# mLSTM features in three blocks of 128 partitions instead of four of 96, and a fourth weight place that is freed earlier in the second layer

### Which function is being tuned?

```python
uc = jax.nn.silu(ml_conv(u, conv_w, conv_b))          # u: 384 features = 4 heads of 96
q = jnp.einsum('blhd,hde->bhle', uch, w_q)             # per head, 96 x 96
k = jnp.einsum('blhd,hde->bhle', uch, w_k) * (ML_D ** -0.5)
v = jnp.einsum('blhd,hde->bhle', uh, w_v)
...
return (hn + skip * uc) * jax.nn.silu(z)               # z: 384 features, elementwise
...
x = x + g1x * (jnp.concatenate([mla_x, ml_x, na_x], axis=-1) @ w_out)
```

### What was edited?

Four things are rewritten together. First, u, its convolution, the gate and the mLSTM output lie as three blocks of 128 partitions (`ML_C`). A head then covers parts of one or two blocks (`BLOCKS`), so q, k and v are sums of six products in place of four; the weights of q, k and v are laid out in six blocks, with zero rows where a head does not reach, which POOL clears and eighteen small loads fill. Second, the output sum takes eight products of 128 rows, and `w_out` comes in two pieces of 2 MB, not three smaller ones. Third, in the second layer the rows for the experts go into `XG` tiles and not into `WORK`, so the fourth place only waits for the transposes; the third gathered tile (`e = 3`), which takes an `XG` place that now holds such rows, waits for the second matmul gather. Fourth, six second matrices are loaded at the head of that stage, not four.

```diff
-        return [0, half, 1, half + 1]
-    return [e - half, e] if e >= half + 2 else []
+        return [0, half, 1, half + 1, 2, half + 2]
+    return [e - half, e] if e >= half + 3 else []
...
-        out += [("wo_mla", l), ("wo_ml", l), ("wo_na", l)]
+        out += [("wo_a", l), ("wo_b", l)]
...
-        s += [("pu", l, h) for h in range(ML_H)]
+        s += [("pu", l, c) for c in range(ML_C)]
...
-        s += [("pP", l, "C", 3), ("cols", l), ("nan", l, 2), ("conv", l, 3)] + ([("iota", l)] if l == 0 else [])
+        s += [("pP", l, "C", 3), ("cols", l), ("nan", l, 2)] + ([("iota", l)] if l == 0 else [])
...
-        s += [("mqk", l, 0), ("nT", l, 0), ("pz", l, 2), ("mqk", l, 1), ("nT", l, 1), ("pz", l, 3)]
+        s += [("mqk", l, 0), ("nT", l, 0), ("pz", l, 2), ("mqk", l, 1), ("nT", l, 1)]
...
+BLOCKS = [(0, 0), (1, 0), (1, 1), (2, 1), (2, 2), (3, 2)]
+def blocks_of(h):
+    return [(i, c) for i, (hh, c) in enumerate(BLOCKS) if hh == h]
...
+        def h2_row(l, t):
+            return XS[:, t, :] if l < DEPTH - 1 else XG[t - 2]
...
+                    sp.wait_ge(small_zero, p[1] + 1)
                     for w, name in ((wq, "ml_w_q"), (wk, "ml_w_k"), (wv, "ml_w_v")):
-                        sp.dma_start(w, a[name][p[1]].rearrange("h d e -> d h e")).then_inc(small_loaded, 16)
+                        rows = a[name][p[1]].rearrange("h d e -> (h d) e")
+                        for bl, (h, c) in enumerate(BLOCKS):
+                            r0, r1 = max(ML_D * h, P * c), min(ML_D * (h + 1), P * (c + 1))
+                            sp.dma_start(w[r0 - P * c:r1 - P * c, bl, :], rows[r0:r1, :]).then_inc(small_loaded, 16)
...
                 elif home[i] == SLOTS:
-                    sp.wait_ge(h2_stored, 16 * sum(len(tiles_q(m)) for m in range(DEPTH)))
-                    sp.wait_ge(*full_of(("xT", DEPTH - 1, DIRECT - 1, 1)))
+                    sp.wait_ge(*full_of(("hT", DEPTH - 1, 2, 1, 3)))
...
                 if k == "gates":
                     if l == 0:
+                        link(pool.memset(WVT[:, :], 0.0))
+                    else:
+                        pool.wait_ge(*full_of(("y", l - 1, len(rounds(l - 1)) - 1, 1)))
+                    pool.memset(W2R[:, 0:1152], 0.0).then_inc(small_zero, 1)
...
-                    if e >= DIRECT + 3:
-                        pool.wait_ge(*full_of(("xT", l, e - 3, 1)))
+                    if e >= 3:
+                        pool.wait_ge(*full_of(("xT", l, max(e - 3, DIRECT - 1), 1)))
...
-                        ins = pe.matmul(bank_of(s)[0:ML_D, b0:TOK], w[:, kk, s[2] * ML_D:(s[2] + 1) * ML_D],
+                        ins = pe.matmul(bank_of(s)[:, b0:TOK], w[:, kk, s[2] * P:(s[2] + 1) * P],
                                         HT[:, kk, b0:TOK], start=kk == 0, stop=kk == KD - 1)
...
-                    terms = [(MLAT, wm, i) for i in range(3)] + [(MLT, wl, i) for i in range(4)] + [
-                        (NAT, wn, i) for i in range(2)]
+                    terms = [(MLAT, i) for i in range(3)] + [(MLT, i) for i in range(ML_C)] + [(NAT, i) for i in range(2)]
```

More of the change, by code:

```diff
@@ L256, in make_schedule @@
             s += [late[i], turn(late[i - 1])]
-        s += [turn(late[n - 1])] + [("mlT", l, h) for h in range(ML_H)]
+        s += [turn(late[n - 1])] + [("mlT", l, c) for c in range(ML_C)]
         prep = []
@@ L402, in build @@
             add(st)
-            for p in ("wo_mla", "wo_ml", "wo_na"):
+            for p in ("wo_a", "wo_b"):
                 last_job_of_piece[(p, l)] = st
@@ L467, in build @@
         M = sb("BRANCH", 9984)
[L469 to L472, removed]
+        UT = view(M, 0, ML_C, TOK)
+        MQ = view(M, 0, ML_H, TOK, parts=ML_D)
+        ZS = view(M, 2048, ML_C, TOK)
+        UC = view(M, 4096, ML_C, TOK)
         MK = view(M, 6144, ML_H, TOK, parts=ML_D)
@@ L553, in build @@
         RW = view(RWT, 0, KD, N_E)
+        WVT = sb("WVT", 6 * ML_D)
         GATE = sb("GATE", T * N_E)
@@ L768, in spread_sum @@
             return ST[:, 240 + 4 * (h % 2):244 + 4 * (h % 2)]
+        def h2_row(l, t):
+            return XS[:, t, :] if l < DEPTH - 1 else XG[t - 2]
         def conv_tmp(s):
-            return WORK[0:ML_D, 512 * (s[2] % 2):512 * (s[2] % 2) + TOK]
+            return WORK[:, 512 * (s[2] % 2):512 * (s[2] % 2) + TOK]
         def ssq_cols(s):
@@ L930, in _ @@
                                  w_in[:, :, c:c + n]).then_inc(done, 16)
[L931 to L939, removed]
+                elif k in ("wo_a", "wo_b"):
+                    r = 512 * (k == "wo_b")
+                    sp.dma_start(dst.rearrange("p (k n) -> p k n", k=4),
+                                 a["w_out"][l][r:r + 512, :].rearrange("(k p) n -> p k n", p=P)).then_inc(done, 16)
                 else:
@@ L1524, in _ @@
                     if t == 0:
-                        for h in range(ML_H):
-                            pe.wait_ge(*free_of(("pu", l, h)))
+                        for c in range(ML_C):
+                            pe.wait_ge(*free_of(("pu", l, c)))
                     wv = small_views(l)[2]
                     for h in range(ML_H):
-                        ins = pe.matmul(bank_of(s)[:, h * ML_D:(h + 1) * ML_D], UT[:, h, t * P:(t + 1) * P],
-                                        wv[:, h, :], start=True, stop=True)
+                        bl = blocks_of(h)
+                        for i, c in bl:
+                            ins = pe.matmul(bank_of(s)[:, h * ML_D:(h + 1) * ML_D], UT[:, c, t * P:(t + 1) * P],
+                                            wv[:, i, :], start=i == bl[0][0], stop=i == bl[-1][0])
                     ins.then_inc(full_of(s)[0], 1)
@@ L1534, in _ @@
                     wq, wk = small_views(l)[0:2]
-                    pe.wait_ge(uc_ready, conv_n[("conv", l, h)])
+                    bl = blocks_of(h)
+                    pe.wait_ge(uc_ready, conv_n[("conv", l, bl[-1][1])])
                     open_bank(s + ("q",))
-                    pe.matmul(bank_of(s + ("q",))[0:ML_D, c0:TOK], wq[:, h, :], UC[:, h, c0:TOK], start=True,
-                              stop=True).then_inc(full_of(s + ("q",))[0], 1)
+                    for i, c in bl:
+                        ins = pe.matmul(bank_of(s + ("q",))[0:ML_D, c0:TOK], wq[:, i, :], UC[:, c, c0:TOK],
+                                        start=i == bl[0][0], stop=i == bl[-1][0])
+                    ins.then_inc(full_of(s + ("q",))[0], 1)
                     open_bank(s + ("k",))
-                    pe.matmul(bank_of(s + ("k",))[0:ML_D, :], wk[:, h, :], UC[:, h, :], start=True,
-                              stop=True).then_inc(full_of(s + ("k",))[0], 1)
+                    for i, c in bl:
+                        ins = pe.matmul(bank_of(s + ("k",))[0:ML_D, :], wk[:, i, :], UC[:, c, :],
+                                        start=i == bl[0][0], stop=i == bl[-1][0])
+                    ins.then_inc(full_of(s + ("k",))[0], 1)
                 elif k == "mst":
@@ L1758, in _ @@
                             for t in tq:
-                                ins = pe.matmul(bank_of(s + (i,))[:, c * P:(c + 1) * P], XS[:, t, o:o + P], SEND[r][t],
+                                ins = pe.matmul(bank_of(s + (i,))[:, c * P:(c + 1) * P], h2_row(l, t)[:, o:o + P], SEND[r][t],
                                                 start=t == tq[0], stop=t == tq[-1])
@@ L2010, in _ @@
                     q = 24 * l
-                    b, w0, w1, w2 = (c96(q + 8 + h), c96(q + 12 + h), c96(q + 16 + h), c96(q + 20 + h))
+                    b, w0, w1, w2 = [c3(q + o + h) for o in (8, 12, 12 + ML_C, 12 + 2 * ML_C)]
                     u2 = UT[:, h, :].rearrange("p (s t) -> p s t", s=2)
```

65 lines of the change are left out of this document (34 added, 31 removed).

### Where does the old version spend its time?

One profiled execution on the slowest core, in us unless ns is written; L12 is line 12 of the kernel. 1 busy time (PEld: TensorE's weight loads), 2 busy tenths in 40 slices (PEclk: granted clock), 3 DMA queues, 4 the chain that ended last, 5 costly groups with the idle time before them and its releaser, 6 DMA issues.

```text
span 1146.6 us, 12445 instructions
## 1 busy us (share of the span) xinstructions
PE 974.9 (85%) x4417; PEld 537.2 (47%) x4417; DVE 451.5 (39%) x1149; ACT 272.4 (24%) x645; POOL 168.8 (15%) x204
## 2 busy tenths in 40 slices
PE   2799989979799995999999918998999698668872
PEld 0355444645476443755454404745655463433320
DVE  0305653667864245112121252266467732311103
ACT  0301213435443103021111111121436321111100
POOL 3350110201100001211212016002012000102000
PEclk8899989989999997999999968999899899889987
DMA  8962212577300009358888741522485033389973
GB/s 266 325 162 70 78 69 74 187 254 275 93 1 1 0 3 394 109 195 328 318 319 316 256 168 37 178 74 73 147 281 161 1 147 129 129 345 415 417 320 141
DMA packets 68442, 208.11 MB, mean 182 GB/s; under 512 B 10163, under 2 KB 18599, under 8 KB 59164
## 3 DMA queue, kind: packets, MB, share of 16 engines
q1 hardware_dynamic: 56416, 181.51, 42.9%
q0 software_dynamic: 9040, 16.25, 4.8%
q10 hardware_dynamic: 2924, 9.53, 2.2%
HBM read 199.99 MB, written 18.69 MB: 191 GB/s over the span
## 4 chain that ended last, share of the span: by engine, by line
PE 73%; DVE 12%; issue 5%; DMA 4%; POOL 2%; ACT 2%; ACTq 1%; SPq 0%; DVEq 0%; POOLq 0%
PE bank L1783 15%; PE bank L1701 8%; PE bank L1501 8%; PE bank L1489 8%; PE bank L1807 7%; PE bank L1411 7%; PE bank L1642 3%; PE bank L1575 3%; PE bank L1458 3%; POOL ST L1044 2%; PE bank L1553 2%; PE bank L1663 2%; PE bank L1759 2%; DMA BRANCH<-in_w_mod 1%; PE bank L1561 1%
## 5 line engine op out<-in xcount | busy, mean ns | idle before, releaser
L1783 PE MATMUL bank<-RINGW,NA 128*128 128x512 f32 (+1 forms) x448 | 176.9, 625 | 25.6 <-issue 23.2
L1783 PEld LDWEIGHTS bank<-RINGW,NA 128*128 128x128 f32 (+1 forms) x448 | 69.1, 174 | 126.4 <-issue 126.4
L1044 POOL TENSOR_TENSOR ST<-ST,RT 128x1 f32<-128x1 f32 (+4 forms) x46 | 51.4, 1117 | 502.3 <-DVE ST L1911 233.8
L1501 PE MATMUL bank<-RINGW,H 128*128 128x512 f32 (+4 forms) x384 | 119.0, 470 | 0.0
L2398 DVE SCALAR_TENSOR_TENSOR BRANCH<-BRANCH,bank 128x256 f32<-128x256 f32 x24 | 10.1, 421 | 237.9 <-ACT BRANCH L1355 237.9
L1489 PE MATMUL bank<-H,RINGW 128*96 128x512 f32 (+1 forms) x256 | 98.6, 543 | 4.0 <-ACT H L1158 2.7
L1701 PE MATMUL bank<-RINGW,H 128*128 128x512 f32 (+1 forms) x216 | 93.6, 593 | 0.0
L1501 PEld LDWEIGHTS bank<-RINGW,H 128*128 128x128 f32 x384 | 68.7, 190 | 49.4 <-issue 45.6
L1489 PEld LDWEIGHTS bank<-H,RINGW 128*96 128x96 f32 x256 | 41.6, 165 | 56.7 <-issue 51.9
L1701 PEld LDWEIGHTS bank<-RINGW,H 128*128 128x128 f32 (+1 forms) x216 | 40.6, 190 | 50.1 <-issue 50.0
L1411 PE MATMUL bank<-IDENT,WORK 128*128 128x128 f32 (+1 forms) x244 | 34.7, 291 | 34.3 <-DVE WORK L1913 33.2
(11 more groups left out here) (280 smaller groups left out, 1414.0 us busy)
## 6 DMA issues: line engine op xcount, KB each, us to landing
RINGW<-in_moe_w SPq DMA_DIRECT2D x56, 1024.0 KB, 11.3
RINGW<-in_w_mod SPq DMA_DIRECT2D x23, 2048.0 KB, 8.2
W2R<-in_moe_w SPq DMA_DIRECT2D x15, 1024.0 KB, 5.4
PROJ<-in_moe_w SPq DMA_DIRECT2D x11, 1024.0 KB, 16.8
WORK<-in_moe_w SPq DMA_DIRECT2D x8, 1024.0 KB, 18.6
RINGW<-in_w_in SPq DMA_DIRECT2D x4, 1536.0 KB, 8.3
RINGW<-in_w_out SPq DMA_DIRECT2D x4, 1536.0 KB, 10.7
RINGW<-in_w_in SPq DMA_DIRECT2D x2, 2048.0 KB, 9.4
```

Source lines behind the costliest of these rows:

```text
L1044: pool.tensor_tensor(r[:, 0:w], m[:, 0:w], POOL_HALF[:, 0:w], ALU.pow).then_inc(rstd_ready, 1)
L1501: ins = pe.matmul(bank_of(s)[:, 0:nn], HT[:, kk, t * P:(t + 1) * P], wv[:, kk, off:off + nn], start=kk == 0, stop=kk == KD - 1)
L1783: ins = pe.matmul(bank_of(s)[seats, :], XGT[n % 2][:, kk, seats], w[:, kk, :], start=kk == 0, stop=kk == KD - 1)
```

### What were the times without the change?

| what | value |
|---|---|
| median of 3 runs | 1157.05 us (1155.04 to 1159.86) |
| the profiled execution's own time | 1148.31 us |
| its span in the profile | 1146.6 us |
| PE busy | 974.9 us, 85% of the span |
| DVE busy | 451.5 us, 39% |
| ACT busy | 272.4 us, 24% |
| POOL busy | 168.8 us, 15% |
| moved by DMA | 208.11 MB |

### What did the forecast say?

It took PE to bound the projections and remaining transfers to bound layer 2's expert stage. Terms summed to 48.7 us off 1148.31, giving 1099.6; with 8.7 to the median, 1108 us, range 1096 to 1120.

### What happened to the run time?

The kernel now needs 3.4% less time.

The changed kernel takes **1118.31 us** (median of 4 runs, 1115.84 to 1120.02) against 1156.05 (1152.28 to 1159.86) for the kernel before on the same chip: ratio 0.9662, 95% interval 0.9618 to 0.9707. The forecast was 1108, range 1096 to 1120: right direction, inside the range, 10 us too low. The profiled execution took 1115.84 us (span 1114.1), 32.5 less than that of the kernel before; forecast were 48.7.

A forecast was written before the change was run, and what follows sets the result against it.

The forecast's parts named there:

- output sum: Output sum, eight products for nine in 8 groups and then 4: 10.3 us less.
- v to q/k: Stretch from v to the q/k products: 2.4 us less in layer 1, 3.5 us less in layer 2.
- features: Features scaled and gated on DVE, three steps for four: 2.25 us less over both layers.
- 1.1 for the clock: Layer 2, 815 to 820 us: granted clock may stay up once the waits are gone; 1.1 us, 0 to 2.25.
- Projections: u projection, three blocks for four: 6.92 us less in each layer, 13.8 us in all.
- the rival that swallowed the projection saving: Layer 1 before v: DVE and GpSimd end the wait without moving along; 1128 us, 4%.
- Experts: Layer 2's expert stage: 32 transfers left for 36, last pair 15.3 us earlier; bounds 3.85 and 31.
- The rival of the early start alone: Layer 2's experts: early loads buy only the start, 3.85 us for 15.3; 1119.8 us, 9%.
- PE as the bound: Layer 2's expert stage: DMA stays ahead and PE limits, 16 us more gained; 1092 us, 7%.
- the three edits: Layer 2's experts: two-place output weights, WORK free after the last transpose, six early second matrices; together 15.3 us.
- The third gather's landing: Layer 2's experts: third gathered tile waits for the second gather, lands before PE wants it; no cost.
- Small loads and clears: Before v: GpSimd clears and eighteen small loads for three, at most 1.88 us an issue; hidden, no cost.

The follow-up runs named there:

- experts_only: The kernel before with only the three edits on layer 2's experts, four blocks of 96 and three-piece output weights kept: 1144.35 us, ratio 0.9877.
- w2_four: The changed kernel with four second matrices loaded ahead of layer 2's experts in place of six: 1116.81 us.
- work_late: The changed kernel with the fourth weight place loaded only after the second gather and its rows read from it, as before: 1122.96 us.
- again: The changed kernel run again with nothing edited: 1117.11 us, ratio 0.9661; its profiled execution took 1108.07 us.
- warm: The changed kernel with 39 unread TensorE products added in the waits ahead of and within layer 2's first transposes: 1111.31 us.
- head_late: The changed kernel with six unread products behind the head's last modulation product, to start layer 1's u projection later: 1113.76 us.
- best_head: The changed kernel with warm's products, a seventh early second matrix, two loads moved behind the last pair's, and 40 unread head products: 1103.34 us, ratio 0.9552.

### Why was the prediction right, and what was 10 us off?

The second profile of the changed kernel makes the fairest pair with the one before: summed over the span in slices of 2 us, PE's busy time times what is missing from a clock of 1.00 is 40.1 us there and 41.0 before; in the first one it is 47.9. Rows that were not shown yet, from the chain of the kernel before, of the changed kernel's second profile and of experts_only, and then the stages by the first two chains:

```profile
459.48 9.50 PE bank L1759 x64
...
850.37 3.61 PE bank L1458 x32
...
908.21 3.67 PE bank L1642 x8
...
933.06 31.13 PE bank L1701 x72
```

```profile
907.60 27.69 PE bank L1720 x64
```

```profile
705.04 29.94 PE bank L1491 x64
...
917.58 5.48 PE bank L1644 x8
```

| stretch, up to the start of | before | changed | gain | forecast |
|---|---|---|---|---|
| u projection, layer 1 | 47.38 | 46.72 | 0.7 | 0 |
| its end | 27.68 | 20.84 | 6.8 | 6.9 |
| output sum, layer 1 (v to q/k, features) | 285.33 | 281.50 | 3.8 | 3.9 |
| layer 1's expert stage | 99.09 | 90.75 | 8.3 | 6.9 |
| u projection, layer 2 | 238.23 | 239.50 | -1.3 | 0 |
| its end | 27.68 | 22.90 | 4.8 | 6.9 |
| end of layer 2's grid (v to q/k) | 124.98 | 121.26 | 3.7 | 3.5 |
| output sum, layer 2 (features) | 82.69 | 84.13 | -1.4 | 0.75 |
| end of layer 2's first pair | 69.64 | 65.93 | 3.7 | 3.4 |
| last pair | 107.13 | 93.23 | 13.9 | 15.3 |
| end of the span | 36.77 | 39.54 | -2.8 | 0 |
| sum | 1146.6 | 1106.3 | 40.3 | 47.6, and 1.1 for the clock |

**Projections, v to q/k, features, output sum.** As sized. The wait before v in layer 1 did move along with PE (3.00 us of 4.32 are left), so the rival that swallowed the projection saving is out; layer 2's waits went as told. All three feature steps of layer 1 stand 1.5 us apart.

**Experts.** The mechanism was right in all its steps, and the table of seven kernels shows it: the stage is bound by the transfers left. The size: 32 transfers took 93.46 us, 2.92 each, for the 91.8 forecast; with the first pair's end as mark the gain is 13.6 in the first profile and 13.9 in the second, for 15.3. The rival of the early start alone is out (w2_four, work_late), and so is PE as the bound: it waited 1.86 to 5.05 us before each of the last four pairs of the first profile. (The forecast set 103.28 us against seven free rounds, 82; from the second pair to the last there are six, 70, so PE's free pace was further ahead than it said.) Of the three edits behind it only two act; the output weights in two places do nothing there (experts_only). The third gather's landing stands in the chain (986.89), but held PE for 0.65 us only.

**Small loads and clears.** Hidden, as told. The eighteen loads of layer 1 were issued in 10.1 us (from 70.02), 0.56 each, where my bound was 1.88; doubled in number, they still cost nothing. Each load lands 6 to 11 us after its issue, and the landings overlap. The Trainium skill's fixed 2.0 us a transfer (DMA: Bandwidth & Descriptors, Anatomy of one DMA) is given there for transfers that GpSimd issues; the forecast's estimate had put it on loads that SP issues, and it does not add up along SP's queue here.

**The clock, the term that failed.** I had put it at +1.1 us, 0 to 2.25, as if the change could only give clock back, and at one place. It took some 7 us on the path even in the better execution: 2.1 in the u projection of layer 2 (22.90 for 20.84), 2.1 at the first score product of its attention (5.75 for 3.67), 2.9 in the last pair (9.96 for 7.09; in the first profile it took 7.09). With the 1.4 of the experts and the 1.1 that did not come these make 9.5; the other rows of the table, some up and some down, give about 1 of it back, and 8.5 is what lies between the forecast and the 40.2 by which 1108.07 stands under 1148.31. The dip that the term was read from stayed (0.60 at 798).

Nothing shows that the change brought these losses. The last pair's comes and goes in one program. At the first two places experts_only has the features of the kernel before, and it pays there too: 29.94 for 27.68 and 5.48 for 3.67. The one execution of the kernel before that I counted from was quick at both: that was luck, and I took it for the rule. Its total of lower clock was no smaller (41.0 against 40.1), but more of it fell where it costs little: 7.8 us in the stretch up to the last pair, which waits for transfers, against 2.5 in the changed kernel (slices of 1 us).

In the execution profiled first, the modulation weights landed 2.0 us later (the u projection starts at 48.74 for 46.72), and the grid of layer 1 ran at half clock for longer (188.33 in its chain), 4.4 us. What is left of the miss is small: I added 8.7 us from the profile to the median, and the median of 1118.31 stands 10.2 above 1108.07. The changed kernel's runs lie between 1107 and 1120, and the quickest ones are where I had put the median.

**What stays open.** Why the clock falls at the head of layer 1's grid, and what ends the fall. In twelve of the fourteen profiles it falls during the grid's first score products. In five of them (before, again, w2_four, work_late, warm) it is back before the next step, in the other seven it stays down through that step and on. In the first profile PE is busy without a gap for the 37 us up to the grid and through the start of the fall; it is the same program as again's, and a late start does not decide either (head_late). The two profiles without a fall, head_late and best_head, are the two with unread products in the head; two profiles are no proof, and no run tests it.

### What carries over to other kernels?

Where a stage is bound by transfers, count those still ahead of its last consumer, not the places won or the time of the first load: two early loads more were worth 5 us, a seventh that pushed the others forward nothing, and a seventh that didn't, together with two loads moved behind those of the last pair, 7. A saving in TensorE time is paid out at the clock that is granted afterwards, so price it at both levels for each stretch that begins behind a wait, and don't take the clock of one profiled execution for the clock that the next one gets. And where single runs of one program differ by 10 us, a stage's length in the profile settles a 5 us question that medians of four runs cannot.

### What did the hardware show that I had not expected?

- The granted clock fell to half while PE was at work, behind 37.32 us in which it was busy for 37.32, and in two executions of one program the fall was of different length (first profile: 0.52 from 184 to 198 us; second: 0.50 from 182 to 184, 1.00 from 186 to 198). The Trainium skill, TensorE: Matmul & The Clock Gate, Part 1, notes that runs of one kernel differ in how much of it runs cold, which agrees.
- Products that nobody reads can be worth their place: 39 of them in 28 us of waiting kept the clock at 1.00 and gave 3.3 us back on the path, from the u projection (2.1) and the transposes and handover ahead of it (1.2).
- With the weight loads of layer 2's experts queued, 29 to 36 transfers of 1 MB cost 2.87 to 2.98 us each, whatever the order.
